# Half-width panels around the mixes and norms of a decoder block

**Trace summary.** The page is one execution under the profiler, slowest core; times in us unless marked ns, Lnnn a source line. Parts: engine busy times, 40 slices in busy tenths (PEclk is TensorE's granted clock), DMA queues, the critical chain, the costliest instruction groups (busy, mean ns, idle before and its releaser), DMA issues. The chain is left out here.

```text
span 424.5 us, 5200 instructions; the slowest of 8 cores (418.1 to 424.5 us)
## 1 busy us (share of the span) xinstructions
PE 363.6 (86%) x1870; PEld 305.5 (72%) x1870; DVE 304.6 (72%) x446; ACT 249.9 (59%) x369; POOL 35.7 (8%) x46
## 2 busy tenths in 40 slices
PE   0474999999999998878688899987958999999993
PEld 0363888899999995556476698875736888887882
DVE  1398869586988999754564433439588999998984
ACT  2666546446634536658585941446265988887771
POOL 0268000000200000000002510000000000000000
PEclk9966999999999999998696999999898999999998
DMA  8987899904599998886300006459654999999941
GB/s 203 333 293 249 251 268 350 321 24 148 176 318 321 326 315 262 254 276 208 98 2 0 0 2 200 198 168 361 234 212 125 281 323 341 336 337 314 339 196 51
DMA packets 26572, 95.64 MB, mean 225 GB/s; under 512 B 2801, under 2 KB 2801, under 8 KB 26546
## 3 DMA queue, kind: packets, MB, share of 16 engines
q1 hardware_dynamic: 26546, 95.31, 69.2%
HBM read 94.77 MB, written 0.52 MB: 224 GB/s over the span
## 5 line engine op out<-in xcount | busy, mean ns | idle before, releaser
L165 ACT ACTIVATE whi<-raw 128x1024 fp32r<-128x1024 f32 (+2 forms) x65 | 66.7, 1038 | 55.0 <-DMA raw<-in_panels 32.1
L172 DVE TENSOR_TENSOR wlo<-raw,whi 128x1024 fp32r<-128x1024 f32 (+2 forms) x65 | 77.3, 1200 | 22.0 <-ACT whi L165 21.6
L172 DVE TENSOR_TENSOR wlo<-xraw,whi 128x1024 fp32r<-128x1024 f32 x54 | 64.8, 1222 | 7.9 <-ACT whi L165 7.2
L187 PE MATMUL ps<-whi,uhi 128*128 128x296 f32 (+3 forms) x176 | 60.8, 345 | 7.2 <-DVE wlo L172 7.2
L165 ACT ACTIVATE whi<-xraw 128x1024 fp32r<-128x1024 f32 x54 | 56.3, 1058 | 15.2 <-PE ps L189 15.0
L188 PE MATMUL ps<-wlo,uhi 128*128 128x296 f32 (+3 forms) x176 | 59.5, 338 | 0.0
L189 PE MATMUL ps<-whi,ulo 128*128 128x296 f32 (+3 forms) x176 | 59.3, 337 | 0.0
L187 PEld LDWEIGHTS ps<-whi,uhi 128*128 128x128 f32 x176 | 33.3, 189 | 14.1 <-DVE wlo L172 10.9
L187 PE MATMUL ps<-uhi,whi 128*128 128x512 f32 (+1 forms) x96 | 35.1, 366 | 7.0 <-DVE ulo L498 7.0
L249 DVE SCALAR_TENSOR_TENSOR ada_raw<-ada_raw,csil 128x1024 f32<-128x1024 f32 x32 | 38.7, 1250 | 2.0 <-DMA ada_raw<-in_w_ada 2.0
L187 PE MATMUL ps<-whi,u2hi 128*128 128x512 f32 x88 | 36.3, 413 | 1.2 <-DVE u2lo L1270 0.7
(11 more groups left out here) (258 smaller groups left out, 684.1 us busy)
## 6 DMA issues: line engine op xcount, KB each, us to landing
raw<-in_panels SPq DMA_DIRECT2D x58, 512.0 KB, 7.4
xraw<-in_panels SPq DMA_DIRECT2D x54, 512.0 KB, 9.7
ada_raw<-in_w_ada SPq DMA_DIRECT2D x16, 1024.0 KB, 8.6
gsig<-in_w_ada SPq DMA_DIRECT2D x8, 1024.0 KB, 9.3
arena<-in_x SPq DMA_DIRECT2D x4, 1024.0 KB, 12.5
raw<-in_panels SPq DMA_DIRECT2D x4, 384.0 KB, 7.3
raw<-in_panels SPq DMA_DIRECT2D x3, 444.0 KB, 12.6
wuq<-in_w_uq SPq DMA_DIRECT2D x1, 768.0 KB
```

The costliest lines, as they stand in the source:

```text
L165: act.activation(m.whi[:, n % SLOTS, 0:width(n)], raw(m, n), ACT.Copy).then_inc(m.w_hi, 1)
L172: dve.tensor_tensor(m.wlo[:, n % SLOTS, 0:width(n)], raw(m, n), m.whi[:, n % SLOTS, 0:width(n)], ALU.subtract).then_inc(m.w_lo, 1)
L187: pe.matmul(out, lhs[0], rhs[0], start=start, stop=False)
```

**Starting point.**

| what | value |
|---|---|
| time, median of 3 executions | 430.46 us (429.61 to 430.77) |
| span of the profiled execution, slowest of 8 cores | 424.5 us (418.1 to 424.5); its own time is not given |
| busy share of TensorE, VectorE, ScalarE | 86%, 72%, 59% |
| 279 to 300 us (branches) | TensorE busy 17.78 of 21 us, VectorE 15.20, granted clock 0.95 |
| 300 to 320 us (output product, norm) | TensorE busy 14.59 of 20 us, VectorE 12.59, granted clock 0.93, DMA share 0.61 |
| 340 to 360 us (FFN) | TensorE busy 20.00 of 20 us, VectorE 18.95, DMA 332 GB/s at a share of 1.01 |
| 415 to 424.5 us (end) | TensorE busy 2.30 of 9.5 us |
| remainder of one panel, VectorE | 1200 ns |
| rounding of one panel, ScalarE | 1038 ns |

**Reference program.**

```python
y_m = hm @ w_branch_m[l]                # hm: 512 wide
...
y_a = oa @ w_branch_a[l]                # oa: 512 wide
y = jax.nn.sigmoid(gate_m) * y_m + jax.nn.sigmoid(gate_a) * y_a
h = h + gt1 * (y @ w_out[l])
u2 = rmsnorm(h, g_ffn[l]) * (1.0 + sc2) + sh2
gu = u2 @ w_ffn_in[l]
g_, up = gu[..., :D_FF], gu[..., D_FF:]
h = h + gt2 * ((jax.nn.silu(g_) * up) @ w_ffn_out[l])
...
return rmsnorm(h, g_final)
```

**Patch.** The panels of both branch weights, the last four of `w_out` and the last four of `w_ffn_out` hold 256 rows and one half of the columns, in place of 128 rows and all columns. The mixing of the branches, its transposes and its splits are done by halves of the columns, and the first transposes stand ahead of the last branch panel. The products that spread the second gate (`gate(1)`) go ahead of the output product. The splits of the first FFN panels move between the norm's instructions, the remainders of `u2` are made two at a time, and the sums of squares are taken into the mean one by one. At the end ScalarE scales the first half of the output and VectorE the second. The number of matmuls and of bytes stays as it was.

```diff
...
                 if n == P_BM + 2 * RAW + XRAW - 1:
                     sp.dma_start(xown[:, :], io.x[OWN * P:S, :]).then_inc(x_landed, 16)
             for half, c in enumerate(HALVES):
-                sp.wait_ge(out_ready, half + 1)
+                sp.wait_ge((out_first, out_ready)[half], 1)
                 sp.dma_start(io.out[:, c], hn[:, c]).then_inc(out_stored, 16)
             sp.wait_ge(out_stored, 32)
...
                 act.wait_ge(gt_done, i + 1)
                 act.activation(g[:, :], banks(m, 6, D), ACT.Copy).then_inc(gt_ready, 1)
-            for n in range(P_BM + SLOTS, P_OUT + 4):
+            def y_high(i):
+                act.wait_ge(y_turned, i + 1)
+                act.activation(yhi[:, 4 * i:4 * i + 4, :], kn(banks(m, i), 4), ACT.Copy).then_inc(y_hi, 1)
+            for n in range(P_BM + SLOTS, P_OUT + 5):
                 split_hi(act, m, n)
                 if n == P_BA:
                     gate(0, gt1)
-            for i in range(2):
-                act.wait_ge(y_turned, i + 1)
-                act.activation(yhi[:, 4 * i:4 * i + 4, :], kn(banks(m, i), 4), ACT.Copy).then_inc(y_hi, 1)
-            for n in range(P_OUT + 4, P_FI + 4):
+                if n == P_OUT:
+                    y_high(0)
+                if n == P_OUT + 2:
+                    gate(1, gt2)
+                    y_high(1)
+            for n in range(P_OUT + 5, P_FI + 2):
                 split_hi(act, m, n)
-                if n == P_OUT + 5:
-                    gate(1, gt2)
-
-            def sum_squares(i):
-                for half, c in enumerate(HALVES):
-                    act.wait_ge(h_ready, 2 * i + half + 1)
-                    act.activation(squares[:, c], h[:, c], ACT.Square, accum_out=var[:, i, half:half + 1]).then_inc(sq_done, 1)
-
-            sum_squares(0)
+            def sum_squares(i, half):
+                c = HALVES[half]
+                act.wait_ge(h_ready, 2 * i + half + 1)
+                act.activation(squares[:, c], h[:, c], ACT.Square, accum_out=var[:, i, half:half + 1]).then_inc(sq_done, 1)
+            sum_squares(0, 0)
+            for n in range(P_FI + 2, P_FI + 4):
+                split_hi(act, m, n)
+            sum_squares(0, 1)
             for k in range(KT):
                 act.wait_ge(u_ready, k + 1)
                 act.activation(uhi[:, k, :], u2[:, k, :], ACT.Copy).then_inc(u_hi, 1)
...
             hidden_hi(FB - 1)
             for n in range(P_FO + 4, NPANEL):
                 split_hi(act, m, n)
-            sum_squares(1)
+            for half in range(2):
+                sum_squares(1, half)
+            act.wait_ge(hg_ready, 1)
+            act.wait_ge(rms_ready, 2)
+            act.activation(hn[:, HALVES[0]], ya[:, HALVES[0]], ACT.Copy, scale=var[:, 1, 3:4]).then_inc(out_first, 1)
...
-            for n in range(P_BA, P_BA + 2):
-                split_lo(dve, m, n)
-            for n in range(P_BA + 2, P_BA + 4):
-                split_lo(dve, m, n)
-            dve.wait_ge(m.w_used, P_BM + 4)
-            own.then(dve.tensor_tensor(ym[:, :], banks(m, 2, D), m.gsig[:, 0:D], ALU.mult))
-            split_lo(dve, m, P_OUT)
-            dve.wait_ge(m.w_used, P_BA + 4)
-            for half in HALVES:
-                own.then(dve.tensor_tensor(ya[:, half], banks(m, 4, D)[:, half], m.gsig[:, D:2 * D][:, half], ALU.mult))
-            own.wait()
-            for half in HALVES:
-                dve.tensor_tensor(ym[:, half], ym[:, half], ya[:, half], ALU.add).then_inc(y_ready, 1)
-            split_lo(dve, m, P_OUT + 1)
-            for i in range(2):
+            def mixed(i):
+                c = HALVES[i]
+                dve.wait_ge(m.w_used, P_BA + 2 * i + 2)
+                step(dve.tensor_tensor(ya[:, c], banks(m, 4 + i), m.gsig[:, D:2 * D][:, c], ALU.mult))
+                dve.tensor_tensor(ym[:, c], ym[:, c], ya[:, c], ALU.add).then_inc(y_ready, 1)
+            def y_low(i):
                 dve.wait_ge(y_hi, i + 1)
                 dve.tensor_tensor(ylo[:, 4 * i:4 * i + 4, :], kn(banks(m, i), 4), yhi[:, 4 * i:4 * i + 4, :], ALU.subtract).then_inc(y_lo, 1)
-            for n in range(P_OUT + 2, P_OUT + 4):
-                split_lo(dve, m, n)
-            for n in range(P_OUT + 4, P_FI + 1):
+            for i, c in enumerate(HALVES):
+                split_lo(dve, m, P_BA + 2 * i)
+                dve.wait_ge(m.w_used, P_BM + 2 * i + 2)
+                own.then(dve.tensor_tensor(ym[:, c], banks(m, 2 + i), m.gsig[:, 0:D][:, c], ALU.mult))
+                split_lo(dve, m, P_BA + 2 * i + 1)
+            mixed(0)
+            split_lo(dve, m, P_OUT)
+            y_low(0)
+            mixed(1)
+            split_lo(dve, m, P_OUT + 1)
+            split_lo(dve, m, P_OUT + 2)
+            y_low(1)
+            for n in range(P_OUT + 3, P_OUT + 8):
                 split_lo(dve, m, n)
             def residual(i, g, base):
                 dve.wait_ge(gt_ready, i + 1)
                 for half, c in enumerate(HALVES):
-                    dve.wait_ge(*((m.w_used, (P_FI, NPANEL)[i]) if half else (half_done, i + 1)))
+                    dve.wait_ge(m.w_used, (P_FI, NPANEL)[i] - 2 + 2 * half)
                     step(dve.tensor_tensor(ya[:, c], banks(m, 2, D)[:, c], g[:, c], ALU.mult))
                     dve.tensor_tensor(h[:, c], ya[:, c], base[:, c], ALU.add).then_inc(h_ready, 1)
-                if i == 0:
-                    split_lo(dve, m, P_FI + 1)
+                    if i == 0 and half == 0:
+                        split_lo(dve, m, P_FI)
+                if i:
+                    dve.wait_ge(tail_landed, 16)
+                    dve.tensor_tensor(ya[:, HALVES[0]], h[:, HALVES[0]], final[:, HALVES[0]], ALU.mult).then_inc(hg_ready, 1)
+                dve.wait_ge(sq_done, 2 * i + 1)
+                step(dve.tensor_scalar(var[:, i, 0:1], var[:, i, 0:1], 1.0 / D, EPS, ALU.mult, ALU.add))
                 dve.wait_ge(sq_done, 2 * i + 2)
-                step(dve.tensor_tensor(var[:, i, 2:3], var[:, i, 0:1], var[:, i, 1:2], ALU.add))
-                dve.tensor_scalar(var[:, i, 2:3], var[:, i, 2:3], 1.0 / D, EPS, ALU.mult, ALU.add).then_inc(var_ready, 1)
+                dve.tensor_scalar(var[:, i, 2:3], var[:, i, 1:2], 1.0 / D, var[:, i, 0:1], ALU.mult, ALU.add).then_inc(var_ready, 1)
                 dve.wait_ge(rms_ready, i + 1)
             dve.wait_ge(x_landed, 16)
...
             for c in HALVES:
                 dve.tensor_scalar(hn[:, c], h[:, c], var[:, 0, 3:4], None, ALU.mult).then_inc(hn_ready, 1)
-            def u_low(k):
-                dve.wait_ge(u_hi, k + 1)
-                dve.tensor_tensor(ulo[:, k, :], u2[:, k, :], uhi[:, k, :], ALU.subtract).then_inc(u_lo, 1)
+            def u_low(a, b):
+                dve.wait_ge(u_hi, b)
+                dve.tensor_tensor(ulo[:, a:b, :], u2[:, a:b, :], uhi[:, a:b, :], ALU.subtract).then_inc(u_lo, 1)
             for k in range(KT):
                 if k % 4 == 0:
                     dve.wait_ge(h_turned, k // 4 + 1)
                 src = banks(m, k // 4)[:, (k % 4) * P:(k % 4 + 1) * P]
                 dve.tensor_scalar(u2[:, k, :], src, aff2[:, k:k + 1], aff2[:, KT + k:KT + k + 1], ALU.mult, ALU.add).then_inc(u_ready, 1)
-                if k:
-                    u_low(k - 1)
-                if k in (2, 5):
-                    split_lo(dve, m, P_FI + (2 if k == 2 else 3))
-            u_low(KT - 1)
+                if k % 2:
+                    u_low(max(k - 2, 0), k)
+                    if k < KT - 1:
+                        split_lo(dve, m, P_FI + 1 + k // 2)
+            u_low(KT - 1, KT)
             def hidden_lo(i):
                 dve.wait_ge(hid_hi, i + 1)
...
             for n in range(P_FO + 4, NPANEL):
                 split_lo(dve, m, n)
             residual(1, gt2, h[:, :])
-            dve.wait_ge(tail_landed, 16)
-            for half, c in enumerate(HALVES):
-                dve.scalar_tensor_tensor(out=hn[:, c], in0=h[:, c], scalar=var[:, 1, 3:4], in1=final[:, c], op0=ALU.mult, op1=ALU.mult).then_inc(out_ready, 1)
+            c = HALVES[1]
+            dve.scalar_tensor_tensor(out=hn[:, c], in0=h[:, c], scalar=var[:, 1, 3:4], in1=final[:, c], op0=ALU.mult, op1=ALU.mult).then_inc(out_ready, 1)
         @block.tensor
         def _(pe):
...
                     mm = pe.matmul(banks(m, 6, D)[:, k * P:(k + 1) * P], m.gcol[:, i * KT + k:i * KT + k + 1].broadcast_to([P, P]), m.ident, start=True, stop=True)
                 mm.then_inc(gt_done, 1)
-            def half_panel(n, half, bank, x, k, start, stop):
+            def rows_panel(n, bank, x, k, start, stop):
                 panel_ready(pe, m, n)
-                return product(pe, banks(m, bank + half), [y[:, k, :] for y in x], [y[:, 0, half * BANK:(half + 1) * BANK] for y in panel(m, n, 1)], start, stop)
-
-            def rows_panel(n, bank, x, k, start, stop):
                 for half in range(2):
-                    mm = half_panel(n, half, bank, x, k, start, stop)
```

(73 more changed lines are left out.)

**After the run.** Faster: a run takes 1.2% less time than it did.

| | before | after |
|---|---|---|
| time, median of 4 | 430.03 us | 423.78 us (423.58 to 424.23) |
| ratio | 1 | 0.9877, interval 0.9842 to 0.9912 |
| spans of the 8 cores in the profiled execution | 418.1 to 424.5 us | 415.0 to 421.8 us |

By the medians the kernel is faster by 6.2 us. The ratio of 0.9877 makes it 5.3 us, and its interval runs from 3.8 to 6.8 us. The time of an execution is the span of its slowest core plus 1.8 us, in the profiled one after as well (423.58 and 421.8).

What follows compares the result with a forecast made beforehand. TensorE was taken to set the end of the tail, busy throughout from 340 us on. The terms summed as 430.5 - 5.8 + 0.4 - 0.5 = 424.6 us, with 8 chances in 10 for 422.6 to 427.0 us.

Steps and rivals of the forecast that it cites:

- Branches to output product: From branch matmuls to the output product's end: mixing by halves and gate products fill TensorE's waits, end at 307.7, 5.8 us less.
- Norm: Output product to FFN: gap before transposes falls 0.6 us, TensorE waits about 1.0 us more between `u2` pieces; net 0.4 lost.
- End: After the last matmul: two final scalings side by side take about 0.75 us instead of 1.42; 0.5 us less.
- The rival: In the FFN: drained panel buffers and splits costing 2 us more between `u2` pieces give 432 us; chance of slower 0.03.

**Why the prediction was right.**

The prediction was 424.6 us with a range of 422.6 to 427.0; 423.78 us was measured. Its sum had three terms, and they fared differently: the first held, the second had its size wrong, the third failed.

*Branches to output product, forecast 5.8 us less.* Measured 5.9 us less, on all 8 cores: from the first branch matmul to the last of the output product 26.0 us in place of 31.9. This is the main cause of the measured outcome. With only this part of the change in the kernel before (branch panels by halves of the columns, mixing by halves, the second gate's products ahead of the output product), the same distance took 26.0 us and the kernel 420.8 us against 427.3 us. The forecast took out the wait for the mixing and the slow matmuls behind it, and put TensorE's work in a row: branches with half of the transposes and a short wait, the gate's products, the eight panels of `w_out` with the other half. The trace shows that row, with small misses that cancel: the branches take 12.2 us (forecast 12.4), the gate 1.7 (1.8), and `w_out` with its transposes 12.3 (11.8).

The gain comes from two means that stand in for one another. With only the gate's products moved in the old kernel, the distance was 27.4 us, 4.5 us saved. With the halves but the gate's products in their old place, behind the fourth panel of `w_out`, it was 27.6 us, 4.3 us saved. Together they save 5.9 and not 8.8, since both fill the same idle time of TensorE and both keep its clock up. In the old kernel the granted clock in the 3.8 us behind the gap was 0.55, and matmuls of 512 columns started 0.43 us apart; with the gate moved they started 0.23 us apart from the second on. The Trainium skill, in TensorE: Matmul & The Clock Gate, section "The HAM clock gate", says that the array's clock is set by how busy it has recently been, with 1.2 GHz when idle and 2.4 GHz when busy; the trace agrees, with 0.43 and 0.23 us between starts.

*Norm, forecast 0.4 us more.* The direction was right and the size was not: the distance from the output product's end to the last matmul grew by 1.6 us, from 103.8 to 105.4. The forecast had two parts. The gap ahead of the norm's transposes was to fall by 0.6 us and fell by 0.5, but the reasons given (a first half that is ready earlier, one small step less) bring only 0.1 of it by themselves. They still held in the kernel in which one VectorE instruction, the 1.2 us remainder of the second FFN panel, was moved back ahead of the norm's last steps, and there the gap was 4.21 us, only 0.1 below the 4.31 of before. The other part was priced at 1.0 us of waiting in TensorE, and cost 2.1. This is the term that was mis-sized. It counted the waits behind that instruction, which now stands between pieces of `u2`, and left out the slow matmuls around them. On the slowest core the granted clock was 0.50 for 10 us, and 17 matmuls took 0.60 us or more, where 4 had on the slowest core before. On one core the clock rose after two of them, and there three waits of about 0.6 us show instead, with 104.9 us in all. With that single instruction moved back the distance was 103.9 us, and with the whole order around the norm put back 104.0. By these distances the tail would be 1.4 or 1.5 us shorter without the reordering. Some 0.2 us of the 1.6 are not explained by it: with the branch part alone, where the norm is as before, the distance was 104.1 us.

*End, forecast 0.5 us less.* This step failed. From the last matmul to the end of the span it took 7.14 us, against 7.16 before, though the scalings ran side by side in 0.75 us in place of 1.42. The step took the second scaling for what sets the end. But the first store was issued 4.0 us after the last matmul in both kernels, and the two stores together move 0.52 MB at 380 to 400 GB/s, some 1.4 us, without a pause between them: before, the second half was ready (421.98 us) before the first bytes began to move (422.1 us or later). This is read from the traces; no run changed the end alone. In the two other kernels that keep the old end this stretch took 7.26 and 7.32 us, up to 7.75 on one core, so a gain of 0.1 us in some executions is not excluded. The traces show another 0.9 us between the last byte moved and the end of the span. The Trainium skill, in DMA: Bandwidth & Descriptors, section "Latency and other measured facts", puts most of a transfer's fixed cost into the round trip of the receipt from the memory written to; the 0.9 us would fit a cost of that kind, and no run here took it apart.

*The sum.* The forecast terms make 5.9 us less; the distances make 4.3 us less (31.9 + 103.8 + 7.16 against 26.0 + 105.4 + 7.14). The measured time fell by 6.2 us by the medians and by 5.3 us by the ratio, with an interval of 3.8 to 6.8 us that holds all of them. Where the 1 to 1.9 us above 4.3 come from stays open. In the two profiled executions it is the other way round: the slowest core reached the first branch matmul 1.5 us later after the change (283.2 and 281.6 us), and its span fell by 2.7 us only. The cores arrive there up to 6.5 us apart in a single execution, and no run here settles whether the difference is chance. So the time came out 0.8 us below the forecast with two of the three terms too favourable, and part of that closeness is luck.

*The rival, 432 us by a shortage of panels in the FFN.* It did not decide the time: in the profiled execution after, TensorE was busy for 20.00 of 20 us in mid-FFN. In a repeated run of the changed kernel one core of eight did run dry. TensorE waited 1.3 us at once there, and norm and FFN took 107.6 us in place of 105.4; that execution took 425.76 us, the other three 422.4 to 423.1. One core of the kernel with the single instruction moved back ran short as well (104.9 us in place of 103.9). So the margin is thin.

**What to carry to other kernels.**

Before cutting work into halves to cover a dependency, look for independent work of the same engine that can be moved into the gap: here sixteen products moved by a few lines gave 4.5 of the 5.9 us, without a new layout. Price an idle stretch of TensorE with the slow matmuls behind it (nine of them made some 1.8 us here), and keep long instructions of an in-order engine out of the steps that feed TensorE just after it has stood idle. At the end of a kernel with several stores, ask what releases the first one; a second store that was ready earlier brought nothing here, as the first was still on its way.

**What the runs showed of the hardware.**

TensorE's return to the full clock varies between cores that run the same program. Behind the norm, in one execution of the changed kernel, 17 matmuls took 0.60 us or more on three cores and 15, 14, 11, 10 and 2 on the others. With one instruction of VectorE moved back ahead of the norm's last steps it was 3 and 4 on two cores and 9 to 14 on the other six. The Trainium skill, in TensorE: Matmul & The Clock Gate, section "The HAM clock gate", says of the slow matmuls at the start of a kernel that their count differs from run to run of the same kernel; here, behind a wait, it differs between the cores of one execution.

A wait need not lower the clock. In the old kernel with only the gate's products moved, idle times of 0.32 and 1.08 us, with eight transposes between them, left it up on all 8 cores. In the kernel before, with 2.11 and 1.08 us around the same transposes, it fell to the lower level for nine matmuls on the slowest core.
